# Padding the rows of the two split-activation tiles by 16 and 8 bytes in a two-block transformer kernel

## The edit

Each row of `h_hi` gets 4 unused floats (16 bytes) behind its 1024, each row of `h_lo` 2 (8 bytes), and the program works on views of the first 1024 columns. To make room, small tiles are put together: `carry` goes behind `eps_col` in one tile, and the five buffers of 513 floats (`fail`, `left`) become slices of one tile with no gap between them. No instruction is added or taken away, and no shape changes.

```diff
-        h_hi = sb("h_hi", [P, KD, T], F32R)
-        h_lo = sb("h_lo", [P, KD, T], F32R)
-        eps_col = sb("eps_col", [P, 2])
+
+        h_hi = sb("h_hi", [P, KD, T + 4], F32R)[:, :, 0:T]
+        h_lo = sb("h_lo", [P, KD, T + 2], F32R)[:, :, 0:T]
+        eps_mem = sb("eps_mem", [P, 6])
+        eps_col = eps_mem[:, 0:2]
...
-        fail = [sb_in(attn, f"fail{i}", [P, HALF + 1]) for i in range(2)]
+        scans = sb_in(attn, "scans", [P, 5 * (HALF + 1)])
+        fail = [scans[:, i * (HALF + 1):(i + 1) * (HALF + 1)] for i in range(2)]
         beta = [sb_in(attn, f"beta{i}", [P, HALF]) for i in range(4)]
-        left = [sb_in(attn, f"left{i}", [P, HALF + 1]) for i in range(3)]
-        carry = sb_in(attn, "carry", [P, 4])
+        left = [scans[:, i * (HALF + 1):(i + 1) * (HALF + 1)] for i in range(2, 5)]
+        carry = eps_mem[:, 2:6]
```

## The program it belongs to

```python
def first_block(...):
    h = rms_norm(x, norm_mix)
    u_pool, q, k, v, g_a, g_b = split(h @ w_in)
    y_a = pool_mixer(u_pool, w_pool, pool_scale)
    y_b = stick_breaking_attention(q, k, v)
    merged = sigmoid(g_a) * (y_a @ w_branch_a) + sigmoid(g_b) * (y_b @ w_branch_b)
    x = x + merged @ w_out
    h = rms_norm(x, norm_ffn)
    x = x + (silu(h @ w_ffn_gate) * (h @ w_ffn_up)) @ w_ffn_down
    x = x + sigmoid(rms_norm(x, norm_ple) @ w_ple_gate) * (p @ w_ple_proj)
    return rms_norm(x, norm_final)

def second_block(...):
    sh1, sc1, g1, sh2, sc2, g2 = split(silu(c) @ w_ada + b_ada)
    h = rms_norm_2(x, pre_mix_g) * (1 + sc1) + sh1
    x = x + g1 * rms_norm_2(token_mixer(h, ...), post_mix_g)   # mLSTM and sliding-window attention
    h = rms_norm_2(x, pre_ffn_g) * (1 + sc2) + sh2
    return x + g2 * rms_norm_2(conv_ffn(h, ...), post_ffn_g)
```

## The kernel as it stood

| what | value |
|---|---|
| time of the kernel | 2876.04 us median (2875.96 and 2876.12) |
| span of the profiled execution | 2872.1 us (its own device time is not recorded apart) |
| PE (matmuls) busy | 2782.7 us, 97%, 12600 instructions |
| PEld (weight loads) busy | 2223.4 us, 77%, 12600 instructions |
| DVE busy | 1319.2 us, 46% |
| ACT busy | 911.8 us, 32% |
| POOL busy | 812.1 us, 28% |
| mean granted TensorE clock | 0.993 of full speed |
| chain of waits that ended last | PE 85%, DVE 5%, issue 3%, ACT 3%, POOL 2%, DMA 1% |

### Profiler output for the unedited kernel

One profiled execution on the slowest core, in us unless ns is written; L12 is line 12 of the kernel. 1 busy time (PEld: TensorE's weight loads), 2 busy tenths in 40 slices (PEclk: granted clock), 3 DMA queues, 4 the chain that ended last, 5 costly groups with the idle time before them and its releaser, 6 DMA issues.

```text
span 2872.1 us, 30939 instructions
## 1 busy us (share of the span) xinstructions
PE 2782.7 (97%) x12600; PEld 2223.4 (77%) x12600; DVE 1319.2 (46%) x1464; ACT 911.8 (32%) x1453; POOL 812.1 (28%) x436
## 2 busy tenths in 40 slices
PE   8999999999999999999999999998989999999997
PEld 6666788887788888888877677887758888888885
DVE  6777842231434334343353646436273334444446
ACT  6666521122311111111154333355353212222223
POOL 2444522224122222222244221133432222222224
PEclk9999999999999999999999999999999999999998
DMA  3000011121123222221112102132221111111113
GB/s 116 23 23 23 17 50 48 47 104 56 66 100 113 88 88 88 107 77 58 53 44 98 67 31 49 31 81 77 104 82 54 49 52 45 44 52 44 51 45 132
DMA packets 65133, 184.98 MB, mean 64 GB/s; under 512 B 6616, under 2 KB 20184, under 8 KB 64864
## 3 DMA queue, kind: packets, MB, share of 16 engines
q1 hardware_dynamic: 64992, 183.01, 18.9%
HBM read 167.71 MB, written 15.27 MB: 64 GB/s over the span
## 4 chain that ended last, share of the span: by engine, by line
PE 85%; DVE 5%; issue 3%; ACT 3%; POOL 2%; DMA 1%; SPq 0%; POOLq 0%; DVEq 0%; ACTq 0%
PE psum_mem L559 64%; PE psum_mem L619 2%; PE psum_mem L955 2%; PE psum_mem L960 2%; PE psum_mem L957 2%; PE psum_mem L603 2%; PE psum_mem L654 1%; PE psum_mem L709 1%; POOL w_lo L3092 1%; PE psum_mem L657 1%; PE psum_mem L655 1%; PE psum_mem L1032 1%; PE psum_mem L1297 1%; PE psum_mem L997 1%; PE psum_mem L706 1%
## 5 line engine op out<-in xcount | busy, mean ns | idle before, releaser
L3092 POOL TENSOR_TENSOR w_lo<-w_raw,w_hi 128x1024 fp32r<-128x1024 f32 (+1 forms) x233 | 548.6, 2355 | 1742.4 <-ACT w_hi L1322 1742.4
L559 PE MATMUL psum_mem<-h_hi,w_hi 128*128 128x512 f32 x2096 | 654.4, 394 | 18.8 <-ACT h_hi L1355 9.2
L559 PE MATMUL psum_mem<-h_hi,w_lo 128*128 128x512 f32 x2096 | 650.2, 392 | 8.5 <-POOL w_lo L3092 8.5
L559 PE MATMUL psum_mem<-h_lo,w_hi 128*128 128x512 f32 x2096 | 649.6, 391 | 3.6 <-DVE h_lo L2914 2.7
L559 PEld LDWEIGHTS psum_mem<-h_hi,w_hi 128*128 128x128 f32 x2096 | 394.4, 189 | 107.6 <-ACT h_hi L1355 9.2
L559 PEld LDWEIGHTS psum_mem<-h_hi,w_lo 128*128 128x128 f32 x2096 | 394.8, 189 | 94.9 <-POOL w_lo L3092 12.6
L559 PEld LDWEIGHTS psum_mem<-h_lo,w_hi 128*128 128x128 f32 x2096 | 394.5, 189 | 89.6 <-DVE h_lo L2914 3.9
L1322 ACT CAST w_hi<-w_raw 128x1024 fp32r<-128x1024 f32 (+1 forms) x233 | 234.0, 1004 | 616.1 <-PE psum_mem L559 496.7
L2150 DVE TENSOR_TENSOR tmp_mem<-psum_mem,norm_row 128x1024 f32<-128x1024 f32 x44 | 53.9, 1224 | 280.8 <-PE psum_mem L559 280.8
L2475 DVE TENSOR_TENSOR x_block<-x_block,psum_mem 128x1024 f32<-128x1024 f32 x88 | 107.3, 1220 | 68.5 <-PE psum_mem L559 65.9
L3142 POOL TENSOR_TENSOR beta<-beta,left 128x128 f32<-128x128 f32 (+2 forms) x96 | 87.7, 915 | 141.0 <-DVE left L2266 139.0
(11 more groups left out here) (382 smaller groups left out, 4137.9 us busy)
## 6 DMA issues: line engine op xcount, KB each, us to landing
ada_raw<-in_w_ada SPq DMA_DIRECT2D x48, 512.0 KB, 4.8
w_raw<-in_w_up_b SPq DMA_DIRECT2D x44, 512.0 KB, 3.3
w_raw<-in_w_in_a SPq DMA_DIRECT2D x32, 512.0 KB, 3.3
w_raw<-in_w_ffn_gate SPq DMA_DIRECT2D x22, 512.0 KB, 3.6
w_raw<-in_w_ffn_up SPq DMA_DIRECT2D x22, 512.0 KB, 3.3
w_raw<-in_w_ffn_down SPq DMA_DIRECT2D x22, 512.0 KB, 4.5
w_raw<-in_w_down_b SPq DMA_DIRECT2D x22, 512.0 KB, 3.3
w_raw<-in_w_in_b_ml SPq DMA_DIRECT2D x16, 512.0 KB, 3.4
```

The lines of the kernel that those rows point to most:

```text
L559: made = e.matmul(pairs.half(use, half), wt, x[:, half_of(half)], start=at == 0 and part == 0, stop=at == len(rhs) - 1 and part == 2, skip ...
L3092: e.tensor_tensor(w_lo[:, i, 0:width], w_raw[:, i, 0:width], w_hi[:, i, 0:width].bitcast(F32), ALU.subtract).then_inc(*S.of("w_lo", c))
```

## A guess before measuring

TensorE, busy 97% of the span, was taken to bound the kernel; a shift might move about 7,900 matmuls on h by 8 to 20 us, but no change beyond a few us was expected: 2873 us, between 2830 and 2895.

## Timing with the edit

Change in run time: +1.3%.

The change makes the kernel slower: 2914.21 us (2913.37 and 2915.05) against 2876.04 us, a ratio of 1.0134 with a 95% interval of 1.0115 to 1.0153. The profiled execution took 2913.37 us and its span is 2911.6 us, 39.5 us more than before.

What follows compares the result with a forecast made beforehand.

Steps and rivals of the forecast that it cites:

- TensorE bounds the kernel and its pace is the only term: Whole kernel: matmuls busy 97% of the span at almost full clock; no instruction added or removed, so only matmul pace counts.
- An excess that doesn't depend on either address: Matmuls on h and hid: 13.2 ns each over 213.3 ns, taken as a fixed cost that the shift leaves alone.
- 13.2 ns above 512 columns at 2.4 GHz: Matmuls on h: 226.5 ns between starts against 213.3 ns for 512 columns at one column per cycle.
- The 2.6 ns between h and hid: Matmul steps, 226.5 ns on h and 229.1 on hid: an address can move the pace about 1%, 20 us in all.
- 7,900 matmuls: Count of matmuls reading h: about 6,300 in the helper and some 1,600 elsewhere; 1 ns each moves the time 8 us.
- the slow side: Reads of h: rows off a wider boundary cost an extra piece, 9 ns a matmul, 71 us, to 2947 us.
- A collision of weight loads and moving reads: Matmuls on h: if padding ended such a collision causing the whole excess, 104 us would go; held unlikely.

## Afterwards

### Why the prediction was wrong

The prediction was 2873 us, between 2830 and 2895; the kernel took 2914 us.

**The main cause.** Back-to-back matmuls, each with its own weight load, start 226.6 to 227.4 ns apart when the row of activations begins a multiple of 256 bytes from its weights (in phase), and 228.1 to 234.6 ns apart for tiles that kept one other distance. Before the change every row of the activation tiles h_hi and h_lo (h for short) was in phase with its weights. Padding h_hi's rows by 16 bytes put seven of eight of them out of phase, and h_lo, which this padding moved by 128 bytes and whose rows then advance by 8 more each, has no row in phase. The step, the time from one matmul's start to the next, went from 227.3 to 232.4 ns on 5,344 matmuls and from 227.3 to 233.3 ns on 2,672: 43 us, less 2 us on hid_a, the tiles of the first block's feed-forward, which came into phase by the move. PE is busy for 97% of the span and these matmuls follow one another without a wait, so it all arrives at the end: 39.5 us in the span, 38.2 us in the time. Moving unpadded h by 32 bytes costs even more (ratio 1.0159), moving h and weights together by 32 bytes costs nothing (0.9999), nor does moving half of h_hi's rows and all of h_lo by 256 bytes (1.0002), and bringing the hid tiles of both blocks' feed-forwards (hid_a and hid_b) into phase makes the kernel of before faster (0.9969).

**TensorE bounds the kernel and its pace is the only term.** Right. The granted clock was 0.993 before and 0.992 after, and PE's idle time 89.4 and 88.6 us.

**"An excess that doesn't depend on either address looks like a fixed cost of a matmul with its weight load, which a shift of a few bytes leaves alone."** This is the step that failed. The even steps in the timeline were taken as a scan over addresses, but rows, halves and weight blocks lie 4096, 2048 and 512 bytes apart, all multiples of 256: the stretch sampled a single phase, the good one. Evenness there said nothing on a shift of 8 or 16 bytes. The same trace had uneven steps next to it: on hid_a, 64 bytes off, they repeat 225.7, 229.3 and 231.7 ns in turn by the trace's start times. Of the 13.2 ns above 512 columns at 2.4 GHz, all stayed and 5 to 6 ns came on top; there was nothing to win by moving h. The least step in any run, 226.6 ns, is still 13 ns above 213.3, and no run here shows what these are. The Trainium skill ("TensorE: Matmul & The Clock Gate", section "Back-to-back issue gap") gives about 216 ns for 512 columns in isolation; no run here leaves the weight load out, so that figure isn't tested.

**The 2.6 ns between h and hid, which "says that an address can move the pace by about 1%".** The right clue at half its size. hid_a was 64 bytes off, the mildest of the distances seen. The trace before had harder ones: steps of 232.7 to 234.1 ns on ya and yb, the inputs of the branch projections, and on hid_b, 32 and 96 bytes off. With their 6 ns on 7,900 matmuls the slow side would have been 47 us, and the range, which ended at +19 us, would have held the result.

**The slow side, "rows that no longer begin on a wider boundary", 9 ns a matmul.** The sign was right, the size, which no row gave, too large, and the reason wrong. With weights and h moved together by 32 bytes, h's rows begin on the same boundaries as in the kernel with h alone moved, and the first takes 2875 us and the second 2921 us.

**A collision of weight loads and moving reads.** The prediction had it as a thing that padding might end, and gave it little weight; padding brought on a loss. The Trainium skill ("TensorE: Matmul & The Clock Gate", Part 2, "Step-by-step: what each phase is for") says: "Loading the next tile's weights doesn't steal SBUF read bandwidth from the running matmul." The measurement is hard to square with that: the pace depends on where the two operands lie relative to each other, by up to 7 ns in 227. That they disturb each other in SBUF is the obvious reading, but it was only argued: no run took the weight loads away, or traced the reads.

**The packing of the small tiles** cost nothing in time: with it alone the kernel took 2876 us (ratio 1.0001).

### What to carry to other kernels

A scan over addresses in a trace is worth only as much as its steps are fine: before a layout change is called neutral, ask which distances between weights and activations, modulo 256 bytes, the trace has at all, and compare tiles that differ in them. Where float32r matmuls of 512 columns, each with its own weight load, run back to back, let all their moving tiles begin a multiple of 256 bytes from the weight tiles and keep row lengths a multiple of that; here it is worth 2.5% of a step, and 192 and 160 bytes of unused space ahead of hid_a and hid_b gave 0.3% of the kernel. Padding to "spread" addresses is to be measured and not assumed.

### What the runs showed of the hardware

- Steps of 128x128 by 512-column float32r matmuls by distance, modulo 256 bytes, at full clock: 0 bytes 226.6 to 227.4 ns (h, hid_a, hid_b); 32 bytes 233.1 to 233.6 (h, hid_b, ya, yb); 64 bytes 228.1 to 230.4 (hid_a, ya, yb); 96 bytes 231.3 to 234.6 (hid_a, hid_b, ya, yb); 128 bytes 232.3 to 233.0 (hid_a, hid_b); 160 bytes 234.3 (hid_b); 224 bytes 232.8 to 233.1 (ya, yb).
- A slow pace carries over from one matmul to the next: with h_lo alone out of phase, h_hi's matmuls, themselves in phase, took 230.9 ns instead of 227.3. It also outlasts its cause: after the change the first 9 or so matmuls on hid_a, in phase, behind those on h went at 224 to 236 ns, and all after them at 226.7 ns. Where the distance changes all the time, as after the change, the means lie further apart: matmuls of w_lo on h_hi took about 227 ns where the row was 48 bytes off and about 242 ns where it was 16 bytes off, so neither distance has a price of its own.
- The Trainium skill ("SBUF — State Buffer", section "Operand start alignment") says that an operand may start at any multiple of its element size, and that this is about legality and not speed. The runs add a price: up to 7 ns on a step of 227 ns for TensorE, and GpSimd's product of beta and left went from 915 to 1013 ns each when five buffers of 513 floats were packed without gaps.
